# Two alternating homes for the first halves of the gate and up weights

**Profiler page.** One profiled execution on the slowest core, in us unless ns is written; L12 is line 12 of the kernel. 1 busy time (PEld: TensorE's weight loads), 2 busy tenths in 40 slices (PEclk: granted clock), 3 DMA queues, 4 the chain that ended last, 5 costly groups with the idle time before them and its releaser, 6 DMA issues.

```text
span 1317.0 us, 21272 instructions
## 1 busy us (share of the span) xinstructions
PE 1088.0 (83%) x8154; PEld 646.8 (49%) x8155; DVE 489.2 (37%) x848; ACT 285.0 (22%) x350; POOL 25.1 (2%) x49
## 2 busy tenths in 40 slices
PE   9999999999998767777778889767667777779685
PEld 8999888868876333233333333323333333233332
DVE  5544399995534222223222222232222222322223
ACT  5333365345512011110011111100000111111012
POOL 1202020000000000000000000000000000000000
PEclk9999999999998887887889999887878787889888
DMA  8546533534565799999999999999999999999992
GB/s 320 181 162 187 191 128 132 188 128 175 209 263 216 318 429 429 427 428 428 430 429 428 427 428 429 430 428 427 428 428 430 429 428 427 428 429 430 428 427 118
DMA packets 59353, 448.72 MB, mean 341 GB/s; under 512 B 4094, under 2 KB 4224, under 8 KB 35648
## 3 DMA queue, kind: packets, MB, share of 16 engines
q1 hardware_dynamic: 58320, 446.71, 82.2%
q0 software_dynamic: 720, 0.60, 0.5%
q10 hardware_dynamic: 288, 1.06, 0.2%
HBM read 446.25 MB, written 2.10 MB: 340 GB/s over the span
## 4 chain that ended last, share of the span: by engine, by line
PE 48%; DMA 43%; DVE 4%; issue 2%; ACT 1%; SPq 1%; DVEq 0%; ACTq 0%
DMA wbuf<-in_ffn_w_up 43%; PE bank L1585 16%; PE bank L1265 8%; PE bank L1383 7%; PE bank L1342 5%; PE bank L1606 2%; PE bank L1314 2%; PE bank L1563 1%; PE bank L1618 1%; DVE w_split L808 1%; PE bank L1291 1%; SPq L419 1%; PE bank L1524 1%; PE bank L1360 1%; DVE arena L853 0%
## 5 line engine op out<-in xcount | busy, mean ns | idle before, releaser
L1585 PE MATMUL bank<-wbuf,arena 128*32 128x256 f32 (+1 forms) x3520 | 344.0, 521 | 170.1 <-DMA wbuf<-in_ffn_w_up 152.9
L1585 PEld LDWEIGHTS bank<-wbuf,arena 128*32 128x32 f32 (+1 forms) x3520 | 162.9, 145 | 359.0 <-issue 253.1
L1166 DVE TENSOR_TENSOR arena<-bank,arena 128x128 f32<-128x128 f32 (+1 forms) x30 | 9.4, 314 | 508.6 <-ACT arena L728 508.6
L1214 DVE TENSOR_TENSOR y<-bank,y 128x512 f32<-128x512 f32 x240 | 146.3, 682 | 136.2 <-PE bank L1618 136.2
L808 DVE TENSOR_TENSOR w_split<-wbuf,w_split 128x4096 fp32r<-128x4096 f32 x29 | 128.2, 4422 | 77.1 <-ACT w_split L579 77.1
L579 ACT ACTIVATE w_split<-wbuf 128x4096 fp32r<-128x4096 f32 x29 | 105.2, 3626 | 148.4 <-DMA wbuf<-in_w_in 120.6
L723 ACT ACTIVATE arena<-bank 128x256 f32<-128x256 f32 (+1 forms) x30 | 12.6, 419 | 565.1 <-PE bank L1585 565.1
L1606 PE MATMUL bank<-wbuf,arena 128*32 128x512 f32 (+1 forms) x960 | 126.9, 595 | 1.6 <-DMA wbuf<-in_ffn_w_down 1.6
L1618 PE MATMUL bank<-arena 32*128 32x512 f32 (+1 forms) x480 | 93.4, 615 | 26.6 <-ACT arena L733 26.6
L1618 PEld LDWEIGHTS bank<-arena 32*128 32x128 f32 (+1 forms) x480 | 35.6, 184 | 86.7 <-issue 68.9
L1342 PE MATMUL bank<-w_split,x_hi 128*128 128x512 f32 x320 | 77.1, 393 | 0.0
(11 more groups left out here) (314 smaller groups left out, 842.7 us busy)
## 6 DMA issues: line engine op xcount, KB each, us to landing
wbuf<-in_ffn_w_gate SPq DMA_DIRECT2D x60, 2048.0 KB, 18.1
wbuf<-in_ffn_w_up SPq DMA_DIRECT2D x60, 2048.0 KB, 22.6
wbuf<-in_ffn_w_down SPq DMA_DIRECT2D x60, 2048.0 KB, 22.0
wbuf<-in_w_in SPq DMA_DIRECT2D x21, 2048.0 KB, 7.6
wbuf<-in_w_out SPq DMA_DIRECT2D x8, 2048.0 KB, 8.0
y<-in_x SPq DMA_DIRECT2D x4, 1024.0 KB, 8.6
wbuf<-in_w_in SPq DMA_DIRECT2D x4, 512.0 KB, 9.2
result<-y SPq DMA_DIRECT2D x4, 512.0 KB, 3.2
```

The lines of the kernel that those rows point to most:

```text
L1214: V.tensor_tensor(cols, bank[SCATTER_BANK[s]][:, :], cols, ALU.add).then_inc(y_added, 1)
L1585: ins = mm(bank[4][S * j:S * (j + 1), 0:width], xTe[:, kk * S:(kk + 1) * S], wbuf[:, b, j // (J // 2), a:a + width], start=(kk == 0), stop ...
```

**Old kernel.**

| what | value |
|---|---|
| time, median of 3 runs | 1316.91 us (1316.68 to 1319.49) |
| the profiled execution's own time | 1319.02 us |
| its span | 1317.0 us |
| TensorE busy | 1088.0 us (83%) |
| VectorE, ScalarE busy | 489.2 us (37%), 285.0 us (22%) |
| DMA, mean over the span | 341 GB/s, 448.72 MB |
| chain that ended last, by engine | PE 48%, DMA 43%, DVE 4%, issue 2% |
| largest entry of the chain by line | DMA `wbuf<-in_ffn_w_up` 43% |

**Computes.**

```python
def hier_moe(x, wg, bg, we, be, w_gate, w_up, w_down):
    t = x.reshape(B * S, D)
    g_prob = jax.nn.softmax(t @ wg + bg, axis=-1)
    g_top_v, g_top_i = lax.top_k(g_prob, 1)
    grp = g_top_i[:, 0]
    e_sel = (the chosen group's logits of t @ we + be)
    top_v, top_i = lax.top_k(e_sel, TOP_K_INNER)          # 2
    gate = g_top_v * jax.nn.softmax(top_v, axis=-1)
    combine = (gate at the two chosen experts, else zero)
    for gi in range(N_GROUPS):                            # 4 x 8 experts
        h = jax.nn.silu(einsum('td,edf->tef', t, w_gate[gi])) * einsum('td,edf->tef', t, w_up[gi])
        y = y + einsum('tef,efd->td', h * combine[:, gi, :, None], w_down[gi])
    return y

# in the layer
x = x + mix @ w_out
x = x + hier_moe(rmsnorm(x, norm2_g), ...)
return rmsnorm(x, final_norm_g)
```

**Patch.** The first halves of gate and up get two homes, by turns of the load's number: even loads go to `wbuf` third 0, odd ones to `hT` (free once the output projection is done) and to a piece of the arena. Load 1's first halves are issued right behind expert 0's down weights, without the table; load 2's wait for the first half of load 0 to be used. In the loop the first halves of load j wait for those of load j-2 instead of j-1. Second halves and down weights wait as before. As the sources of loads 1 and 2 are fixed to experts 1 and 2, these are always listed, with or without tokens (`before[0:NE, 3:4]` is 1 in rows 0 to 2). TensorE chooses the home by a branch in each block. The `down_v` view names the same bytes in another way.

```diff
-    down_v = ffn_w_down[0].rearrange("g e (h p b) d -> (g e) h p b d", h=2, b=2)
+    down_v = ffn_w_down[0].rearrange("g e (h p b) d -> (g e h) p b d", h=2, b=2)
...
+        up_odd = carve(HALF)
+        first_halves = [[wbuf[:, 0, 0, :], wbuf[:, 0, 1, :]], [hT[:, :, :].rearrange("p k t -> p (k t)"), up_odd]]
...
+        first_half_full = [sem(f"first_half_full{n}") for n in range(2)]
...
-            def load_gate_up(e, half):
-                ks = slice(8 * half, 8 * half + 8)
-                load(half, 0, gate_v[e][:, ks, :])
-                load(half, 1, up_v[e][:, ks, :])
+            def load_first_half(e, home):
+                for kind, src in enumerate((gate_v, up_v)):
+                    dst = first_halves[home][kind].rearrange("p (k c) -> p k c", k=8)
+                    sp.dma_start(dst, src[e][:, 0:8, :]).then_inc(first_half_full[home], 16)
+
+            def load_second_half(e):
+                load(1, 0, gate_v[e][:, 8:16, :])
+                load(1, 1, up_v[e][:, 8:16, :])
...
-            for half in range(2):
-                sp.wait_ge(w_free[half], FRONT_USES[half])
-                load_gate_up(0, half)
+            sp.wait_ge(w_free[0], FRONT_USES[0])
+            load_first_half(0, 0)
+            sp.wait_ge(w_free[1], FRONT_USES[1])
+            load_second_half(0)
             sp.wait_ge(w_free[2], FRONT_USES[2])
             load_down(0)
+            load_first_half(1, 1)
             sp.wait_ge(tables_made, 1)
-            loads = sp.value_load(tables[0:1, N_LOADS:N_LOADS + 1], min_val=2, max_val=NE)
+            loads = sp.value_load(tables[0:1, N_LOADS:N_LOADS + 1], min_val=3, max_val=NE)
+            blocks = sp.value_load(tables[0:1, L_BLOCKS + 1:L_BLOCKS + 2], min_val=1, max_val=MAX_BLOCKS)
+            sp.wait_ge(gu_half, blocks)
+            load_first_half(2, 0)
             with sp.Fori(1, loads) as j:
                 e = sp.value_load(tables[0:1, bass.ds(j + L_EXPERT, 1)], min_val=1, max_val=NE - 1)
                 blocks = sp.value_load(tables[0:1, bass.ds(j + L_BLOCKS, 1)], min_val=1, max_val=MAX_BLOCKS)
-                sp.wait_ge(gu_half, blocks)
-                load_gate_up(e, 0)
+                with sp.If(j > 2):
+
+                    earlier = sp.value_load(tables[0:1, bass.ds(j + (L_BLOCKS - 1), 1)], min_val=1,
+                                            max_val=MAX_BLOCKS)
+                    with sp.If(j % 2 > 0):
+                        sp.wait_ge(gu_half, earlier)
+                        load_first_half(e, 1)
+                    with sp.Else():
+                        sp.wait_ge(gu_half, earlier)
+                        load_first_half(e, 0)
                 sp.wait_ge(gu_done, blocks)
-                load_gate_up(e, 1)
+                load_second_half(e)
                 sp.wait_ge(down_done, blocks)
                 load_down(e)
...
-            link(V.tensor_tensor(per_expert[:, 1:2], per_expert[:, 1:2], ident[0:NE, 0:1], ALU.max))
+            link(V.tensor_tensor(per_expert[:, 1:2], per_expert[:, 1:2], before[0:NE, 3:4], ALU.max))
...
             def gate_up(n, S, load):
                 J, width = P // S, F * S // WIDE
-                pe.wait_ge(xTe_made, n + 1)
-                for b in range(2):
-                    for kind in range(2):
-                        pe.wait_ge(w_full[b][kind], load * 16 + 16 * (W_LOADS[b][kind] + 1))
+                def half(b, weights):
                     for k in range(8):
                         for j in range(J):
                             a = k * F + j % (J // 2) * width
                             kk = 8 * b + k
                             ins = mm(bank[4][S * j:S * (j + 1), 0:width], xTe[:, kk * S:(kk + 1) * S],
-                                     wbuf[:, b, j // (J // 2), a:a + width], start=(kk == 0), stop=(kk == KD - 1),
+                                     weights[j // (J // 2)][:, a:a + width], start=(kk == 0), stop=(kk == KD - 1),
                                      skip_group_check=True)
-                    ins.then_inc(gu_half if b == 0 else gu_done, 1)
+                    return ins
+
+                with pe.If(load % 2 > 0):
+                    pe.wait_ge(xTe_made, n + 1)
+                    pe.wait_ge(first_half_full[1], load * 16 + 16)
+                    half(0, first_halves[1]).then_inc(gu_half, 1)
+                with pe.Else():
+                    pe.wait_ge(xTe_made, n + 1)
+                    pe.wait_ge(first_half_full[0], load * 16 + 32)
+                    half(0, first_halves[0]).then_inc(gu_half, 1)
+                for kind in range(2):
+                    pe.wait_ge(w_full[1][kind], load * 16 + 16 * (W_LOADS[1][kind] + 1))
+                half(1, [wbuf[:, 1, 0, :], wbuf[:, 1, 1, :]]).then_inc(gu_done, 1)
```

More of the change, by code:

```diff
@@ L444, in _ @@
                         sp.dma_start(y[:, t, :], x_v[:, t, :]).then_inc(x_in[t], 16)
-            def load_gate_up(e, half):
-                ks = slice(8 * half, 8 * half + 8)
-                load(half, 0, gate_v[e][:, ks, :])
-                load(half, 1, up_v[e][:, ks, :])
-            def load_down(e):
-                load(2, 0, down_v[e][0])
-                load(2, 1, down_v[e][1])
-            for half in range(2):
-                sp.wait_ge(w_free[half], FRONT_USES[half])
-                load_gate_up(0, half)
+            def load_first_half(e, home):
[5 more added lines that the diff above has]
+                load(1, 1, up_v[e][:, 8:16, :])
+            def load_down(e):
+                load(2, 0, down_v[e * 2])
+                load(2, 1, down_v[e * 2 + 1])
+            sp.wait_ge(w_free[0], FRONT_USES[0])
+            load_first_half(0, 0)
+            sp.wait_ge(w_free[1], FRONT_USES[1])
+            load_second_half(0)
             sp.wait_ge(w_free[2], FRONT_USES[2])
             load_down(0)
+            load_first_half(1, 1)
             sp.wait_ge(tables_made, 1)
-            loads = sp.value_load(tables[0:1, N_LOADS:N_LOADS + 1], min_val=2, max_val=NE)
+            loads = sp.value_load(tables[0:1, N_LOADS:N_LOADS + 1], min_val=3, max_val=NE)
+            blocks = sp.value_load(tables[0:1, L_BLOCKS + 1:L_BLOCKS + 2], min_val=1, max_val=MAX_BLOCKS)
+            sp.wait_ge(gu_half, blocks)
+            load_first_half(2, 0)
             with sp.Fori(1, loads) as j:
@@ L736, in _ @@
             act.wait_ge(tables_made, 1)
-            blocks = act.value_load(tables[0:1, N_BLOCKS:N_BLOCKS + 1], min_val=2, max_val=MAX_BLOCKS)
+            blocks = act.value_load(tables[0:1, N_BLOCKS:N_BLOCKS + 1], min_val=3, max_val=MAX_BLOCKS)
             first_wide = act.value_load(tables[0:1, B_WIDE:B_WIDE + 1], min_val=0, max_val=1)
@@ L1180, in _ @@
             dve.wait_ge(tables_made, 1)
-            blocks = dve.value_load(tables[0:1, N_BLOCKS:N_BLOCKS + 1], min_val=2, max_val=MAX_BLOCKS)
+            blocks = dve.value_load(tables[0:1, N_BLOCKS:N_BLOCKS + 1], min_val=3, max_val=MAX_BLOCKS)
             first_wide = dve.value_load(tables[0:1, B_WIDE:B_WIDE + 1], min_val=0, max_val=1)
@@ L1637, in _ @@
             pe.wait_ge(h2_made, 3)
-            blocks = pe.value_load(tables[0:1, N_BLOCKS:N_BLOCKS + 1], min_val=2, max_val=MAX_BLOCKS)
+            blocks = pe.value_load(tables[0:1, N_BLOCKS:N_BLOCKS + 1], min_val=3, max_val=MAX_BLOCKS)
             first_wide = pe.value_load(tables[0:1, B_WIDE:B_WIDE + 1], min_val=0, max_val=1)
```

**Effect.** Faster: a run takes 0.52% less time than it did.

The changed kernel takes 1310.36 us (median of 4 runs, 1310.26 to 1311.64) against 1317.31 us of the kernel before (median of 4, one run more than above, 1316.68 to 1319.49): 7 us less, ratio 0.9948 with a 95% interval of 0.9936 to 0.996. The profiled run took 1310.37 us with a span of 1308.3 us.

The account below looks back on a forecast made before the run. The prediction took the expert loop to be bound by weight transfers at 429 GB/s. Sum: 1316.9 - 9.8 (early transfers) + 0.3 (added branch) = 1307.4 us, range 1304.5 to 1310.5 us.

Parts of the forecast that it names:

- The forecast of 9.8 us: Hole before the expert loop: load 1's first halves, 4.19 MB at 429 GB/s, move there, making later landings 9.8 us earlier.
- TensorE's added branch: In each block: hidden where TensorE waits for weights, showing only in the first and last blocks; 0.3 us, a guess.
- load 2's first halves: At the first block: still released at about 435 us, so the remaining hole in the queue stays.
- The looser waits inside the loop: Expert loop: bring nothing by themselves, as they can't move more bytes per microsecond than the busy DMA engines' 429 GB/s.
- The tail: Last two experts: transfer issued at 1226.4 us, landing at 1251.3 us and last gate and up at 1273 us shift by 9.8 us.
- The way to a slower kernel: Loop: expert 1 or 2 without tokens loaded in vain, 12.6 MB, 29.3 us, giving 1336.4 us; chance about 1 in 8.

Follow-up runs that it names:

- near code: Changed kernel with the same TensorE instructions reordered: narrow block's gate and up before the wide block's, even home's before the odd one's; 1306.05 us, ratio 0.9919.

**Why the prediction was right, and which term was too small.**

**The main cause.** The transfers of load 1's first halves, 4.19 MB, moved from the loop, which is bound by the DMA engines at 429 GB/s, to a stretch ahead of it in which the queue stood empty for some 23 us. With the two transfers alone put back behind the first block's first half, the kernel took 1320.2 us, and so 9.9 us more than the changed kernel; with one of the two put back it took 1315.5 us, in between. The forecast of 9.8 us, worked out from the bytes and the rate, held.

**Where 3 us went.** The forecast was 1307.4 us, the measured time is 1310.4 us, 7.0 us under before instead of 9.5; it lies inside the range of 1304.5 to 1310.5 us by 0.1 us only, which is luck. The step that was off is a term of the sum: for TensorE's added branch the prediction put 0.3 us as a guess that no row bore out, said to be hidden everywhere but in the first and the last blocks. In the first block the cost was 3.6 us: 3.2 us more wait ahead of it and 0.4 us in its first half. Where the loop's code had run before, the guess was about right: ahead of its last gate and up TensorE waited 1.99 us before the change (first line) and 2.14 us after it (second line), and all such waits from 445 to 1290 us are 1.84 us on the mean of 8 before and 2.09 us on the mean of 10 after.

```profile
1271.08 1.99 issue
```

```profile
1262.88 2.14 issue
```

The prediction also said that load 2's first halves would still be released at about 435 us. They went out at 437.4 us, though the front part was 1.3 us ahead in this profiled run. With the measured term the sum is 1317.3 - 9.8 + 3.6 = 1311.1 us.

**What made the term large.** Not the branch's own work: with the same branches, waits and register work, but the narrow block's and the even home's code placed first, TensorE waited 1.60 us ahead of its first block instead of 4.82, as before the change (1.65), and the kernel took 1306.1 us. The change put two more copies of a half's matmuls between the loop's start and the code that the first block runs: four halves' worth instead of two. In the changed kernel the first instruction transfer is seen at about 428.6 us, inside the wait, with the rows ready at 426.65 and the first matmul at 431.47 us. Before the change and with the near code the first one is seen just behind the first matmul, so TensorE didn't wait for it. With load 1's first halves issued only behind the router's table, weights were still moving until about 430.3 us; the first instruction transfer came at their end, at about 430.6 us, the wait grew to 7.74 us and the time to 1313.3 us. The Trainium skill, page "Runtime: NRT & Kernel Launch", section "Instruction fetch mechanics", says that a taken branch to a place outside the fetched window forces a DMA fetch before execution goes on; the instruction transfers inside the waits of 4.82 and 7.74 us, and their absence from those of 1.65 and 1.60 us, agree with it. That the longer wait is such a fetch is shown by what lengthens and shortens it; which instructions the fetched bytes hold can't be read from the trace. The kernel with the transfers put back waited 3.72 us with the same code for TensorE, and why 1.1 us less stays open.

**Why it wasn't hidden.** The release of the next transfers waits for the first block's first half, and the queue is empty at that time. So each microsecond by which TensorE begins later is a microsecond at the end of a loop that has no slack in its transfers: from the release to the last weight byte it took 842.8, 842.9 and 842.5 us in the three kernels with both early transfers (the changed one, the one with near code, the one with the transfers behind the table), though their releases lay up to 7 us apart. Later in the loop TensorE waited for gate or up weights 39 times, 135 us in all, between 445 and 1290 us, no instruction transfer is seen between 450 and 1290 us, and the queue stayed full; there the branch cost nothing that can be seen.

**The other steps.** The looser waits inside the loop were said to bring nothing, and without the early transfers the kernel was 3.5 us slower than before; from the release to the last weight it took 852.1 us with them and 853.1 us without, so they bring 1 us at most. The tail was said to shift as a whole: the transfer of up weights through which the chain enters the last experts was issued at 1217.9 instead of 1226.4 us, and the last gate and up began at 1265.0 instead of 1273.1 us with the same 15.65 us. So it did, by 8.5 and 8.1 us, where the 9.8 us less the 2.3 us by which the release came later make 7.5 us. The way to a slower kernel, an expert 1 or 2 without tokens that is now loaded in vain, didn't come about: the page counts 60 half loads before and after.

**What to carry to other kernels.**

When a stretch is bound by transfers, its end moves by the bytes that go out before it begins and by the moment at which the queue restarts, and by nothing that loosens waits inside it. So look for the first event that releases the queue, and treat everything ahead of it, TensorE's jump into the loop's first body included, as critical path. In a loop with branches, try the code that the first pass runs right behind the branch (4.3 us here, 3.2 us of them the wait), and keep bulk transfers away from the moment of a first jump (3.0 us here).

**What the runs showed of the hardware.**

- The first jump to code farther off cost: from the rows' hand-over to the first matmul TensorE took 4.82 us with four halves' worth of matmuls to jump over, 1.65 us with two (before the change) and 1.60 us with none (near code). The same instructions in another order make 3.2 us.
- Only the first passes pay: ahead of the last gate and up the wait is 2.14 us with the added branch and 1.99 us without, and from 450 to 1290 us no instruction transfer is seen in either kernel.
- An instruction transfer can come late for bulk transfers: with weights running at 429 GB/s until about 430.3 us the first one was seen at about 430.6 instead of 428.6 us, the same wait was 7.74 us, 2.9 us more, and the kernel 3.0 us slower.
- A late start went with a lower clock: in the window from 430 to 435 us the granted clock was 0.50 (1.2 GHz) in the changed kernel. In the four kernels with the long wait the first half took 5.82 to 6.47 us, against 5.55 us before the change and 5.40 us with the near code. It doesn't grow with the wait: the longest half stands behind the wait of 3.72 us, and 5.87 us behind that of 7.74 us.
